# A hybrid decoder step on one core: sample states at six slots each, and three of their loads four slots apart

## Chip, cores and metric

The kernel runs on one NeuronCore of one Trainium2 chip. The metric is device time in microseconds of one execution; the time before is 3271.81 us, the median of 3 runs (3268.45 to 3281.53). The profile is of one further execution.

## What is computed

One inference step of a two-layer decoder trunk, for a prompt of 256 positions and 8 sample sequences of 8 new positions each, 320 rows in all, all in float32. Per layer, cut to what matters here:

```
h   = rms_norm(x) @ w_in                  # q, k, v | z | x, B, C | dt | pooled rows
mix = concat(stick_breaking_attention(q, k, v),   # samples: 2048 cached keys and values, in pages of 128
             rms_norm(ssd(x, B, C, dt, state) * silu(z)),
             multiscale_pool(pooled rows))
x   = x + mix @ w_out
x   = x + w_down(silu(conv(rms_norm(x) @ w_gate)) * (rms_norm(x) @ w_up))
```

For each sample sequence the state space part reads a state of 16 heads x 64 x 128 floats (512 KB), forms `y += C . state . exp(cum)`, and writes the new state `decay * state + sum(B x dt)`. The step also returns the new keys, values, states and histories.

## The kernel before

All five engines run their own hand-written programs, and semaphores join them. A layer has an input projection, a mix stage, an output projection and a feed-forward part; the projections are streams of float32 weights, split into a high and a low part on ScalarE and VectorE and multiplied three times on TensorE.

**The mix stage** is the part that the change touches. Its main work is the attention of the samples over cached keys and values: 128 key pages and 128 value pages of 256 KB in a layer. They come in chunks of eight pages, and the program of each engine runs over *slots*, one key page to a slot: 16 chunks of 8 slots, then 3 more chunks for what trails. In a slot pair TensorE transposes two key pages (`key_page`, L1375, matmuls at L1382), does the step of the even slot, applies two value pages of two chunks before (`value_page`, L1411, L1426), in the first and fifth slot of a chunk adds scores (`chunk_z`, L1385, L1394), and does the step of the odd slot. At the end of a chunk it transposes the softmax weights of the chunk before (`weights_T`, L1408). ScalarE and VectorE copy the transposed keys out in turn (`key_copy`, L936 and L2031), and between them form the weights: `chunk_logs` on ScalarE in the third slot of a chunk (L944), `chunk_argument` on VectorE in the sixth (L2044), `chunk_weights` on ScalarE in the seventh (L953, L955), with a table load whenever the function changes.

**The steps** fill in the state space and pooling work. The dictionary `MIX` (L93 to L108) is the order, written out by hand: slot number to step. `SLOT` is its inverse, and `USE` deals the steps in their order to two banks of PSUM (L112), so a new slot number alone changes no bank. For the sample states the steps are, for sequence i:

- `("T", i, h)`: TensorE transposes half h of the old state, as soon as it has landed (L1524 to L1528); ScalarE copies it out (L992).
- `("Y", i)`: TensorE multiplies the state with C (L1529 to L1536); VectorE adds it to y (L2139).
- `("N", i, h)`: TensorE forms the update (L1537 to L1545); VectorE adds it to the decayed state (L2147). The decay is GpSimd's (`state_decay`, L670), one slot behind `("T", i, 1)`.
- `("sum", 1)`: the mean square of y for its norm. `norm_y` on VectorE (L2176) multiplies y by z one slot behind the last Y, and after the sum the norm runs over the next 12 slots: the square root on ScalarE (L1021), the reciprocal, then eight tiles on VectorE, their high parts on ScalarE, their low parts on VectorE.

States 0 and 1 have their own slots; from state 2 on a loop gives each state five slots, in the order T, Y of the one before, T, N and N of the one before.

**The loads.** SyncE's queue carries the key pages: in its loop it waits until the page of a slot has been transposed, then issues the page eight slots on, into the same place of a ring of eight (L483 to L494). The state loads are issued from the same loop, at given slots (L495 to L502). There are four buffers for eight states. States 1 to 3 are loaded in one slot, three behind `("y", 2, 3)`, which stands in slot 56. A state i from 4 on is loaded three slots behind `("N", i - 4, 1)`, and `state_in` first waits for the store of the state whose buffer it takes (L479). While SyncE waits there, no key page is issued. GpSimd's queue carries the value pages and the stores of new states (`state_out`, L687, L690), one slot behind `("N", i, 1)`.

```python
                        if slot == SLOT["y", 1, 3] + 2:
                            state_in(0)
                        if slot == SLOT["y", 2, 3] + 3:
                            for i in range(1, 4):
                                state_in(i)
                        for i in range(4, NB):
                            if slot == SLOT["N", i - 4, 1] + 3:
                                state_in(i)
```

Of the kernel before, what the change touches and what calls it, by code (L numbers as in the profile page):

```python
# [72 lines left out]
for _t in PARTS:  # L73
# [30 lines left out]
for _i in range(2, NB):  # L104
    _s = 67 + 5 * (_i - 2)
    MIX.update({_s: ("T", _i, 0), _s + 1: ("Y", _i - 1), _s + 2: ("T", _i, 1), _s + 3: ("N", _i - 1, 0),
                _s + 4: ("N", _i - 1, 1)})
MIX.update({98: ("Y", 7), 99: ("N", 7, 0), 100: ("N", 7, 1), 101: ("sum", 1)})  # L108
SLOT = {step: slot for slot, step in MIX.items()}
assert len(SLOT) == len(MIX)  # L110
MIX_BANKS = (3, 7)
# [16 lines left out]
def build(nc, a, o):  # L128

    with ExitStack() as ctx:  # L130
# [247 lines left out]
        def stage(l, m):  # L378

            return l * MEETS + m  # L380
# [50 lines left out]
        def _(sync):  # L431
# [21 lines left out]
            for l in range(DEPTH):  # L453
                s_seq = views[l].s_seq
                if l == 0:
                    x_in(0)
                    for s in range(4):
                        unit(l, B_QKV, s, a["w_in"], 8 * (s % 2), 8, 256 * (s // 2))
                        if s == 0:
                            x_in(1)  # L460
                    sync.dma_start(pages[:], a["page_table"].rearrange("b p -> (b p)").unsqueeze(0)
                                   ).then_inc(pages_loaded, 16)
                    sync.wait_ge(pages_loaded, 16)
                with sync.Fori(0 if l else 1, 3) as i:
                    body(l, i + B_QKV, a["w_in"], 0, 8, i * 512, i * 512 + 256)
                with sync.Fori(0, 3) as i:
                    body(l, i + B_XBC, a["w_in"], 0, 8, i * 512 + XBC, i * 512 + (XBC + 256))
                with sync.Fori(0, 2) as i:
                    body(l, i + B_Z, a["w_in"], 0, 8, i * 512 + ZC, i * 512 + (ZC + 256))
                body(l, B_XP, a["w_in"], 0, 8, XPC, XPC + 256)  # L470

                def state_in(i):

                    if i == 0:
                        written(sync, l, "y", 1, 3)
                    elif i < 4:
                        read(sync, l, "y", 2, 3)
                    else:
                        sync.wait_ge(s_stored[i % 4], l * 32 + 16)  # L479
                    sync.dma_start(s_seq[i % 4][:], a["state_ssm"][l, i].rearrange("(j e) p n -> (e p) j n", e=2)  # L480
                                   ).then_inc(s_loaded[i % 4], 16)

                for q in range(CHUNKS):  # L483
                    for k in range(RING):
                        slot = RING * (q - 1) + k
                        if q == 0:
                            sync.wait_ge(lo_done, (l * BODIES + B_XP + 1) * 8 + 2 * (k // 4) + 2)
                        else:
                            sync.wait_ge(k_T, l * (CHUNKS * 8) + (slot + 1))
                        at_page = (q // 4 * 2 + k // 4) * PAGES + 4 * (3 - q % 4) + k % 4  # L490
                        page = sync.value_load(pages[0:1, at_page:at_page + 1], min_val=0,
                                               max_val=a["cache_k"].shape[1] - 1)
                        sync.dma_start(kring[:, k, :], a["cache_k"][l, page].rearrange("s h d -> s (h d)")
                                       ).then_inc(k_loaded[k], 16)  # L494
                        if slot == SLOT["y", 1, 3] + 2:  # L495
                            state_in(0)
                        if slot == SLOT["y", 2, 3] + 3:
                            for i in range(1, 4):
                                state_in(i)
                        for i in range(4, NB):  # L500
                            if slot == SLOT["N", i - 4, 1] + 3:
                                state_in(i)  # L502

                def out_unit(s, i):
                    unit(l, B_OUT if i is None else i + B_OUT, s, a["w_out"], 8 - 8 * (s % 2), 8,
                         (0 if i is None else i * 512) + 256 * (s // 2))

                def first_out(s):
                    unit(l, B_OUT, s, a["w_out"], (8, 8, 0, 0)[s], 8, 256 * (s % 2))

                sync.wait_ge(k_T, l * (CHUNKS * 8) + CHUNKS * 8 - 4)
                first_out(0)
                sync.wait_ge(k_T, l * (CHUNKS * 8) + CHUNKS * 8)
                first_out(1)
                sync.wait_ge(q_mm, l * GROUPS + GROUPS)
                sync.wait_ge(q_arg, l * CHUNKS + CHUNKS)
                first_out(2)
                for eng in ("pe", "dve", "pool"):
                    sync.wait_ge(at_stage[eng], stage(l, M_MIX))
                first_out(3)  # L520
                with sync.Fori(1, 4) as i:
                    for s in range(4):
                        out_unit(s, i)
                t0 = 0
                for part, tiles in enumerate(PARTS):
                    up, down = B_PART[part]
                    with sync.Fori(0, tiles // 2) as i:
                        body(l, i + up, a["w_gate"], 0, 8, i * 256 + t0 * P, i * 256 + t0 * P, a["w_up"])
                    if part == 2 and l + 1 < DEPTH:
                        body_done(sync, l, B_PART[1][1] + 3)  # L530
                        params_in(sync, l + 1)
                    with sync.Fori(0, 4) as i:
                        body(l, i + down, a["w_down"], t0, tiles // 2, i * 512, i * 512 + 256)
                    t0 += tiles

            for n in range(6):
                c, h = n // 2, n % 2
                T, cols = tokens(c)[1], slice(h * (D // 2), (h + 1) * (D // 2))
# [1112 lines left out]
        def _(dve):  # L1651
# [206 lines left out]
            for l in range(DEPTH):  # L1858
# [148 lines left out]
                for c in range(3):  # L2007
                    T = P if c < 2 else SAMP
# [167 lines left out]
                def norm_y(s):  # L2176

                    cols = slice(SEQ, TOK)
                    if s == SLOT["Y", NB - 1] + 1:
                        dve.tensor_tensor(y[:, :, cols], y[:, :, cols], z[:, :, cols], ALU.mult)  # L2180
                        dve.drain()
                        dve.tensor_tensor(z[:, :, cols], y[:, :, cols], y[:, :, cols], ALU.mult)
                        dve.drain()
                        dve.tensor_tensor(z[:, 0:4, cols], z[:, 0:4, cols], z[:, 4:8, cols], ALU.add).then_inc(y_sq_s, 1)
# [25 lines left out]
                for qn in range(CHUNKS + 3):  # L2210
                    for k in range(8):
                        slot = 8 * qn + k
# [210 lines left out]
```

## Time and profile before

| | |
|---|---|
| median of 3 runs | 3271.81 us (3268.45 to 3281.53) |
| the profiled execution | 3287.52 us |
| its span, first to last instruction | 3285.7 us |
| mean granted clock of TensorE | 0.985 of full speed |
| TensorE busy | 3180.7 us, 97% |
| VectorE, ScalarE, GpSimd busy | 1912.0, 1346.4, 410.4 us |

The mix stage lies at some 325 to 600 us in layer 0 and at 1935 to 2215 us in layer 1. In the rows below PE is TensorE, PEld its weight loads, DVE VectorE, ACT ScalarE, POOL GpSimd and SP SyncE; a bracket at the end of a timeline row is the idle time of the engine just before it and what ended that. A timeline row merges instructions of one line, so its duration covers them all, and the ends of successive rows overlap. PEclk is the granted clock as a share of 2.4 GHz. In slots of the mix stage: `("T", 0, 0)` in slot 55 is at 436.09 us, the boundary behind slot 63 at 452.15, and the last Y, slot 98, at 527.77.

### The profile page before, as it was taken

What the parts mean: (1) busy time and instruction counts of PE and PEld (TensorE: products, weight loads), DVE (VectorE), ACT (ScalarE), POOL (GpSimd) and SP (SyncE); (2) the same over time, 40 slices, a digit from 0 to 9 for tenths busy, and PEclk for the clock granted to TensorE, in tenths of its full rate; (3) what the DMA queues carried; (4) which work ended last, traced back from release to release, by engine and by line L of the source; (5) the groups of instructions that cost most, each with busy time, mean ns of one, the idle gap of its engine ahead of it and who ended that gap; (6) DMA issues with size and microseconds to landing.
All of it is one profiled execution on the core that took longest, in us unless ns stands there. A gap on an engine that the chain in (4) does not pass through costs nothing.

```text
span 3285.7 us, 62396 instructions
## 1 busy us (share of the span) xinstructions
PE 3180.7 (97%) x23776; PEld 3038.2 (92%) x23776; DVE 1912.0 (58%) x3339; ACT 1346.4 (41%) x1663; POOL 410.4 (12%) x513
## 2 busy tenths in 40 slices
PE   7999998999999999999999999979999999999998
PEld 7999676899999999999999987759999999999998
DVE  5574755466653665466756656555666546654664
ACT  4553665444433333233335546563444333333332
POOL 0000654220000000000200026532100000000002
PEclk9999999999999999999999999989999999999999
DMA  6433799744444444444544448985444444444443
GB/s 186 143 119 102 247 304 313 226 141 154 153 143 154 147 147 150 151 153 134 159 135 140 129 133 279 309 287 174 152 149 145 152 145 152 150 146 151 143 152 100
DMA packets 469101, 554.42 MB, mean 169 GB/s; under 512 B 20635, under 2 KB 414444, under 8 KB 468788
## 3 DMA queue, kind: packets, MB, share of 16 engines
q1 hardware_dynamic: 440275, 466.93, 44.3%
q0 software_dynamic: 26192, 84.73, 7.8%
q8 instruction: 117, 1.92, 0.2%
q10 hardware_dynamic: 2449, 0.27, 0.1%
q14 instruction: 68, 0.56, 0.0%
HBM read 535.50 MB, written 16.38 MB: 168 GB/s over the span
## 4 chain that ended last, share of the span: by engine, by line
PE 90%; DVE 2%; ACT 2%; DMA 2%; issue 1%; PEld 1%; DVEq 0%; ACTq 0%; SPq 0%; PEldq 0%; POOLq 0%; POOL 0%
PE ps L1157 26%; PE ps L1159 26%; PE ps L1158 26%; PE ps L1382 3%; PE ps L1394 1%; PE ps L1426 1%; PE ps L1544 1%; PE ps L1534 1%; DMA kring<-in_cache_k 1%; DMA vring<-in_cache_v 1%; PE ps L1471 1%; DMA raw<-in_w_out 0%; PE ps L1408 0%; ACT kT L941 0%; ACT L955 0%
## 5 line engine op out<-in xcount | busy, mean ns | idle before, releaser
L1657 DVE TENSOR_TENSOR wl<-raw,wh 128x1024 fp32r<-128x1024 f32 (+1 forms) x736 | 904.1, 1237 | 993.5 <-ACT wh L776 985.7
L776 ACT ACTIVATE wh<-raw 128x1024 fp32r<-128x1024 f32 (+1 forms) x736 | 764.9, 1041 | 1602.4 <-PE ps L1159 1592.8
L1157 PE MATMUL ps<-fh,wh 128*128 128x320 f32 x2816 | 870.6, 309 | 0.0
L1159 PE MATMUL ps<-fh,wl 128*128 128x320 f32 x2816 | 870.1, 309 | 0.0
L1158 PE MATMUL ps<-fl,wh 128*128 128x320 f32 x2816 | 870.1, 309 | 0.0
L1157 PEld LDWEIGHTS ps<-fh,wh 128*128 128x128 f32 x2816 | 528.6, 188 | 0.2
L1158 PEld LDWEIGHTS ps<-fl,wh 128*128 128x128 f32 x2816 | 528.6, 188 | 0.2
L1159 PEld LDWEIGHTS ps<-fh,wl 128*128 128x128 f32 x2816 | 528.6, 188 | 0.0
L1157 PE MATMUL ps<-hh,wh 128*128 128x320 f32 x1376 | 428.4, 311 | 5.6 <-DVE wl L1657 4.6
L1157 PE MATMUL ps<-ah,wh 128*128 128x320 f32 x1376 | 427.3, 311 | 0.0
L1159 PE MATMUL ps<-hh,wl 128*128 128x320 f32 x1376 | 426.1, 310 | 0.0
L1159 PE MATMUL ps<-ah,wl 128*128 128x320 f32 x1376 | 425.2, 309 | 0.0
L1158 PE MATMUL ps<-hl,wh 128*128 128x320 f32 x1328 | 411.2, 310 | 0.0
L1158 PE MATMUL ps<-al,wh 128*128 128x320 f32 x1328 | 410.3, 309 | 0.0
L1157 PEld LDWEIGHTS ps<-hh,wh 128*128 128x128 f32 x1376 | 259.3, 188 | 7.7 <-issue 5.1
L1157 PEld LDWEIGHTS ps<-ah,wh 128*128 128x128 f32 x1376 | 258.3, 188 | 1.6 <-issue 0.3
L1159 PEld LDWEIGHTS ps<-hh,wl 128*128 128x128 f32 x1376 | 259.2, 188 | 0.0
L1159 PEld LDWEIGHTS ps<-ah,wl 128*128 128x128 f32 x1376 | 258.3, 188 | 0.0
L1158 PEld LDWEIGHTS ps<-hl,wh 128*128 128x128 f32 x1328 | 250.3, 188 | 0.0
L1158 PEld LDWEIGHTS ps<-al,wh 128*128 128x128 f32 x1328 | 249.4, 188 | 0.0
L752 POOL DMA_DIRECT2D out_new_ffn_conv_prompt<-ftail x6 | 3.1, 523 | 1612.1 <-DVE ftail L1749 1612.1
L604 POOL DMA_DIRECT2D vring<-in_cache_v x256 | 139.4, 545 | 237.8 <-issue 131.4
(405 smaller groups left out, 3683.6 us busy)
## 6 DMA issues: line engine op xcount, KB each, us to landing
raw<-in_w_gate SPq DMA_DIRECT2D x88, 1024.0 KB, 5.1
raw<-in_w_up SPq DMA_DIRECT2D x88, 1024.0 KB, 5.1
raw<-in_w_in SPq DMA_DIRECT2D x72, 1024.0 KB, 5.2
kring<-in_cache_k SPq DMA_DIRECT2D x256, 256.0 KB, 4.6
vring<-in_cache_v POOLq DMA_DIRECT2D x256, 256.0 KB, 4.8
raw<-in_w_down SPq DMA_DIRECT2D x64, 1024.0 KB, 5.4
raw<-in_w_out SPq DMA_DIRECT2D x32, 1024.0 KB, 7.5
raw<-in_w_down SPq DMA_DIRECT2D x32, 768.0 KB, 4.6
```

The lines of the kernel that those rows point to most:

```text
L604: pool.dma_start(vring[:, k, :], a["cache_v"][l, page].rearrange("s h d -> s (h d)")).then_inc(v_loaded[k], 16)
L776: act.activation(wh[:, s % 2, half, :], raw[:, s, half, :], ACT.Copy).then_inc(hi_done, 1)
L1157: pe.matmul(out, wh[:, s % 2, kk, w], hi(row), start=first, stop=False)
L1158: pe.matmul(out, wh[:, s % 2, kk, w], lo(row), start=False, stop=False)
L1159: mm = pe.matmul(out, wl[:, s % 2, kk, w], hi(row), start=False, stop=last)
L1382: mm = pe.transpose(ps[4 + n % 2][:, j * P:(j + 1) * P], kring[:, k, j * P:(j + 1) * P], ident)
L1394: mm = pe.matmul(ps[q % 2][32 * j:32 * j + 32, :], qp[:, q // 4, bb, j, :], kT[bb][:, j, :], start=(bb == 0), stop=(bb == 1))
L1426: mm = pe.matmul(ps[6][32 * j:32 * j + 32, 0:P], wz[:, k // 4, k % 4, j, :], vring[:, k, j * P:(j + 1) * P], start=False, stop=last)
L1471: mm = pe.matmul(bank[:, i * T:(i + 1) * T], tk[0:T, 1, h:h + 1].broadcast_to([T, P]), le, start=True, stop=True)
L1534: mm = pe.matmul(bank[:, j * 16:(j + 1) * 16].rearrange("p (e t) -> p e t", e=2), sT[:, i % 2, j * P:(j + 1) * P], csS[:, 2 * j:2 * j + 2, ...
L1544: mm = pe.matmul(bank[:, j * NS:(j + 1) * NS], xw[0:SAMP, (4 * h + j) * P:(4 * h + j + 1) * P], bm[:, i % 2, h * NS:(h + 1) * NS], start=T ...
L1657: dve.tensor_tensor(wl[:, s % 2, half, :], raw[:, s, half, :], wh[:, s % 2, half, :].bitcast(F32), ALU.subtract).then_inc(lo_done, 1)
```

## The change

The slots of the steps from `("T", 1, 0)` on move, in the same order. `("T", 1, 0)` goes from 65 to 64. From state 2 on each state has six slots; the sixth is empty. The last Y goes from 98 to 107, the last N from 100 to 109, and the sum from 101 to 112. On SyncE, states 1, 2 and 3 are loaded in slots 59, 63 and 67 in place of all in 59. On VectorE a drain is added ahead of the product of y and z behind the last Y. The slots of the reloads and stores follow from the slots of N: state 4 is still reloaded in slot 64, states 5 to 7 in 77, 83 and 89 in place of 74, 79 and 84.

```diff
--- before.py
+++ after.py
@@ -100,12 +100,12 @@
        41: ("b", 2), 42: ("x", 2, 0), 43: ("x", 2, 1), 44: ("cum", 2),
        46: ("c", 2, 0), 47: ("c", 2, 1), 48: ("c", 2, 2), 49: ("c", 2, 3),
        51: ("y", 2, 0), 52: ("sum", 0), 53: ("y", 2, 1), 54: ("y", 2, 2), 55: ("T", 0, 0), 56: ("y", 2, 3),
-       57: ("T", 0, 1), 59: ("Y", 0), 60: ("N", 0, 0), 61: ("N", 0, 1), 65: ("T", 1, 0), 66: ("T", 1, 1)}
+       57: ("T", 0, 1), 59: ("Y", 0), 60: ("N", 0, 0), 61: ("N", 0, 1), 64: ("T", 1, 0), 66: ("T", 1, 1)}
 for _i in range(2, NB):
-    _s = 67 + 5 * (_i - 2)
+    _s = 70 + 6 * (_i - 2)
     MIX.update({_s: ("T", _i, 0), _s + 1: ("Y", _i - 1), _s + 2: ("T", _i, 1), _s + 3: ("N", _i - 1, 0),
                 _s + 4: ("N", _i - 1, 1)})
-MIX.update({98: ("Y", 7), 99: ("N", 7, 0), 100: ("N", 7, 1), 101: ("sum", 1)})
+MIX.update({107: ("Y", 7), 108: ("N", 7, 0), 109: ("N", 7, 1), 112: ("sum", 1)})
 SLOT = {step: slot for slot, step in MIX.items()}
 assert len(SLOT) == len(MIX)
 MIX_BANKS = (3, 7)
@@ -494,8 +494,8 @@
                                        ).then_inc(k_loaded[k], 16)
                         if slot == SLOT["y", 1, 3] + 2:
                             state_in(0)
-                        if slot == SLOT["y", 2, 3] + 3:
-                            for i in range(1, 4):
+                        for i in range(1, 4):
+                            if slot == SLOT["y", 2, 3] + 4 * i - 1:
                                 state_in(i)
                         for i in range(4, NB):
                             if slot == SLOT["N", i - 4, 1] + 3:
@@ -2177,6 +2177,7 @@
 
                     cols = slice(SEQ, TOK)
                     if s == SLOT["Y", NB - 1] + 1:
+                        dve.drain()
                         dve.tensor_tensor(y[:, :, cols], y[:, :, cols], z[:, :, cols], ALU.mult)
                         dve.drain()
                         dve.tensor_tensor(z[:, :, cols], y[:, :, cols], y[:, :, cols], ALU.mult)
```

## Rows read from the trace of the kernel before

**Rows 1.** the page: busy time and share of the span, by engine
```profile
PE 3180.7 (97%) x23776; PEld 3038.2 (92%) x23776; DVE 1912.0 (58%) x3339; ACT 1346.4 (41%) x1663; POOL 410.4 (12%) x513
```

**Rows 2.** waits of TensorE, layer 0, 436 to 583 us: total, times, longest
```profile
PE ps L1408 <- ACT wq L955: 8.1, 6, 1.6
PE ps L1382 <- ACT kT L941: 5.4, 4, 3.2
PE ps L1382 <- DMA kring<-in_cache_k: 3.5, 2, 3.1
```

**Rows 3.** the same of layer 1, 2048 to 2198 us
```profile
PE ps L1382 <- DMA kring<-in_cache_k: 3.8, 2, 3.4
```

**Rows 4.** timeline of SyncE, layer 0: start, us, line, transfers
```profile
443.75 6.28 SPq L480 DMA_DIRECT2D s_seq<-in_state_ssm  x3
450.79 7.26 SPq L493 DMA_DIRECT2D kring<-in_cache_k  x5
460.74 0.39 SPq L480 DMA_DIRECT2D s_seq<-in_state_ssm  x1
```

**Rows 5.** DMA issues at 443.75, 444.85, 450.79, 452.11, then all keys: us to landing
```profile
s_seq<-in_state_ssm SPq DMA_DIRECT2D x1, 512.0 KB, 8.8
...
s_seq<-in_state_ssm SPq DMA_DIRECT2D x1, 512.0 KB, 15.4
...
kring<-in_cache_k SPq DMA_DIRECT2D x1, 256.0 KB, 10.5
...
out_new_ssm_sample<-s_seq POOLq DMA_DIRECT2D x1, 512.0 KB, 8.6
...
kring<-in_cache_k SPq DMA_DIRECT2D x256, 256.0 KB, 4.6
```

**Rows 6.** all 16 state loads (L480)
```profile
DMA to landing us min/median/max: 4.1/7.1/15.4
```

**Rows 7.** timeline of TensorE, layer 0, around the second chunk boundary
```profile
452.15 0.66 PE L1408 MATMUL ps<-con,wq 128*128 128x128 f32 x4 [1.62 <-ACT wq L955]
...
455.05 0.66 PE L1528 MATMUL ps<-con,s_seq 128*128 128x128 f32 x4
...
461.31 0.66 PE L1382 MATMUL ps<-con,kring 128*128 128x128 f32 x4 [3.13 <-DMA kring<-in_cache_k]
...
462.82 3.14 PE L1534 MATMUL ps<-csS,sT 128*128 128x16 f32 x16
```

**Rows 8.** windows, layer 0: busy us by engine, then PEclk, DMA share, GB/s
```profile
460.00:465.00 5.00, 3.34 (x21) 3.10 (x21) 0.69 (x1) 1.98 (x4) 3.35 (x3) 0.81 1.05 370
465.00:470.00 5.00, 5.00 (x36) 3.24 (x36) 2.47 (x4) 0.24 (x1) 1.12 (x2) 0.50 0.97 322
...
530.00:535.00 5.00, 5.00 (x35) 4.20 (x27) 3.87 (x7) 1.98 (x3) 1.09 (x2) 0.64 0.96 341
535.00:540.00 5.00, 5.00 (x48) 3.10 (x50) 2.90 (x5) 0.48 (x1) 1.22 (x3) 0.68 0.57 192
...
555.00:560.00 5.00, 3.78 (x31) 3.03 (x29) 4.42 (x10) 4.40 (x9) 1.07 (x2) 0.53 0.75 235
```

**Rows 9.** the same view, layer 1
```profile
2075.00:2080.00 5.00, 4.54 (x28) 4.49 (x32) 0.86 (x2) 0.60 (x1) 0.65 (x1) 0.50 1.05 327
...
2145.00:2150.00 5.00, 5.00 (x33) 4.29 (x35) 3.77 (x7) 1.80 (x3) 1.09 (x2) 0.59 1.01 369
```

**Rows 10.** timeline of TensorE, layer 0, at the last state
```profile
527.77 1.86 PE L1534 MATMUL ps<-csS,sT 128*128 128x16 f32 x16
529.55 0.64 PE L1426 MATMUL ps<-vring,wz 128*32 128x128 f32 x16
530.13 1.16 PE L1544 MATMUL ps<-bm,xw 64*128 64x128 f32 x8
531.21 1.83 PE L1382 MATMUL ps<-con,kring 128*128 128x128 f32 x8
```

## The prediction, made before the changed kernel was run

> **What bounds the kernel now.** The page comes first: TensorE is busy 97% of the span, every other engine 58% or less [rows 1]. So a change to the order of the state steps pays only where TensorE now stands still or runs slowly. That leaves two views of the stretch that the change touches, slots 56 to 127 of the mix stage: TensorE's waits, and its granted clock.
>
> The waits there are of two kinds [rows 2]. 3.5 us in layer 0 are for key pages that have not landed, both of them in one place; layer 1 has the same two waits, 3.8 us [rows 3]. The others, 8.1, 5.4 and 0.8 us, are for ScalarE in the softmax of the attention: for the weights at the end of a chunk of eight slots, for a key copy that stands behind the logarithms, and for the copy of the turned weights. No row has TensorE waiting for a state.
>
> The late key pages are explained by SyncE's timeline [rows 4]. At 443.75 it issues three state loads of 512 KB in one go, and is held for 6.28 us by that. The next key page leaves at 450.79. The first state lands after 8.8 us, the third after 15.4, and the key page issued behind them after 10.5, where the median of all key pages is 4.6 [rows 5]. It lands at 461.26, and TensorE, which wanted it 3.13 us earlier, begins on it at 461.31 [rows 7].
>
> The clock falls right behind this wait. It is 0.81 and 0.50 in the two stretches after 460 us [rows 8] and 0.50 from 2075 us in layer 1 [rows 9]; 0.50 is the lower of the two levels, 1.2 GHz. The Y step at 462.82 then takes 3.14 us [rows 7] against 1.86 for another [rows 10]. A second fall lies at 530 to 540 us (0.64 and 0.68 [rows 8]; 0.59 from 2145 us in layer 1 [rows 9]) without any wait ahead of it: what TensorE did before was Y of the last state, value pages, an N step, and then the key pages at half speed [rows 10]. A third, 0.53 from 555 us [rows 8], follows the longest wait for a key copy, 3.2 us [rows 2], in the norm of y.
>
> **The change, part by part.**
>
> *Loads of states 1 to 3 apart.* No load is added or removed; two leave SyncE four and eight slots later. The key pages of slots 60 to 62 then stand behind one state instead of three. A state takes up to 8.8 us to land [rows 5], with a median of 7.1 [rows 6], so the page of slot 60, issued about 1.5 us after state 1, should be there by about 452 and is wanted at 458.2 (461.31 less 3.13 [rows 7]). The wait goes: 3.5 and 3.8 us, 7.3 in all.
>
> What is late next is the page of slot 65. In slot 64 SyncE still stops for the store of state 0 before it reloads that buffer (460.74 [rows 4]; the store leaves at 452.11 and lands 8.6 us later [rows 5]). Key pages 65 on, and now also state 3, queue behind this wait. With a store of about 7.4 us, an estimate (8.6 had the three loads beside it), and 1.2 us for the reload's own issue (460.74 against the store's landing at 460.7, then one more page), the page leaves at 460.7 and lands between 465.3, by the 4.6 of a key page, and 467.8, by the 7.1 of the state ahead of it [rows 5, 6]. TensorE wants it at the start of the next chunk. From the boundary at 452.15 [rows 7] it has eight bare slots of 1.08 us to go (priced below), three T, one Y, a softmax wait of 1.6 and half a pair of pages: 466.2. I take 0.5 us of waiting in each layer; the ends are 0 and 2.8, the second with TensorE a little sooner at 465.0. Net 7.3 less 1.0, **6.3 us**.
>
> *The clock after that wait.* Two stretches at 0.81 and 0.50 miss (0.19 + 0.50) x 5 us = 3.4 us of full clock [rows 8]. Not all of it is lost, since part is idle; I take 3.1 in each layer. Without a wait of 3 us it should not fall there, as the wait of 1.62 us at 452.15 has no fall behind it [rows 7]. **6.2 us**; the ends are 0 and 8.
>
> *Six slots to a state.* The work is the same: a state costs TensorE two T steps (0.66 each with their overlapping ends [rows 7]; I take 0.5), one Y of 1.78 (527.77 to 529.55) and two N of 1.08 (530.13 to 531.21) [rows 10], 4.9 us in all. From 452.15 to 527.77 lie slots 64 to 97 and about 1.4 us more: 75.6 us, less that, 3.5 of waiting and 3.1 of slow clock, is 67.6 for 34 slots, 2.0 each. They hold 14 T, 6 Y and 12 N, 30.6 us, so the bare slot is 1.08. At six slots to a state a slot is 1.9. No state was waited for at five, so wider room by itself saves nothing. It matters in three ways.
>
> First, the steps end in slot 109 instead of 100 and sum in 112 instead of 101, so other chunks stand without filling. A chunk that ends without steps waits 1.62 us at its boundary, as at 452.15 [rows 7]; that one stays. Of the 14.3 us of ScalarE's waits [rows 2] some 12.3 lie behind it. In their place I expect: 1.6 in the chunk of 64, where a single T stands between the scores and the last key pair, and its copy goes ahead of the logarithms on ScalarE; 0.5 at the boundary behind 87, whose last step is one N of 1.08; 0.1 behind 103, now filled by T and N; 1.6 behind 111, now bare; 3.2 and 1.4 in the chunk of 112, to which the square root and its tables move; and 3.0 in that of 120, where half of the norm's copies now stand beside the softmax. That is 11.4, **2.0 us** less over two layers; the norm's price may be off by 2 us in each, so the ends are a loss of 4 and a gain of 8.
>
> Second, every Y now stands in an odd slot, and so key pages follow it. At five slots four of the eight stood in even slots, with value pages behind; one alone, the last, was followed by value pages and N, and there the clock fell [rows 10]. That order is gone, and I take the second fall to go with it: (0.36 + 0.32) x 5 = 3.4 us at most [rows 8], 3.1 taken as above, in both layers **6.2 us**. The ends are 0 and 6.8.
>
> Third, GpSimd's stores and SyncE's waits for them come every six slots. That is 11.4 us instead of 10, so key pages behind each wait have more time, not less. Nothing.
>
> *T of state 1 one slot earlier; the drain.* State 1 leaves at 443.75 and T is due at about 453.6, which is 9.9 us against 8.8 for a load with two more behind it [rows 5]: nothing, and at most 5.5 if it took the 15.4 of the third. The drain is on VectorE, which is busy 58% [rows 1] and has no wait of TensorE behind it in that slot: nothing; if the cover were gone, well below 1 us.
>
> **Against the change** stands the plain view that a load should leave early. The rows show what early does here: three together kept TensorE waiting 3.13 us for something else [rows 7]. The Trainium skill (DMA: Bandwidth & Descriptors, section Rules for kernel authors) says to issue a DMA early, compute, and wait for it late. By that rule the two moved loads would be the loss, and the sum would end on the slow side, as in the last rival; the trace does not bear the rule out where one queue carries the loads and the key pages.
>
> **The sum.** 6.3 + 6.2 + 2.0 + 6.2 = 20.7 us. The profiled execution took 3287.5 us, of which 3285.7 are the span; it would take 3266.8. It lies 0.5% above the median of the runs, 3271.8 (3268.5 to 3281.5), and the saving, being waits and clock, carries over as it is: **3251 us**.
>
> **The rivals.**
>
> *The wait moves to the page of slot 65.* For it: SyncE stops there already at 460.74 for the store, and state 3 joins the queue. Against it: the store should land sooner with one state beside it. If the page is 2.8 us late in each layer, the clock falls again: (7.3 - 5.6) + 2.0 + 6.2 = 9.9 saved, **3262 us**. Chance 0.15.
>
> *The clock falls as often as before near the last states.* For it: the fall at 530 had no wait ahead of it, so its cause is my reading of one order of steps seen once in a layer. Then 6.3 + 6.2 + 2.0 = 14.5 less what the norm may cost more, about 2: 12.5 saved, **3259 us**. Chance 0.22.
>
> *The third fall goes too*, if the filled chunk of 104 and the norm's later place leave no wait of 3.2 us [rows 2]. Its stretch at 0.53 and the remainder behind it are priced like the second, 3.1 in each layer: 26.9 saved, **3245 us**. Chance 0.15.
>
> *Slower: the states come late.* One mechanism: with less room, T waits for its own load. The rooms are 9.9 us for state 1, about 10.5 for state 2 (issued near 451, wanted near 461.5), and about 9 for state 3 behind the store's wait. It decides at a landing of about 10 us. If each took the 15.4 of the third load, TensorE would wait 5.5 + 4.9 + 6.4 = 16.8 us in each layer, with two falls of the clock, 6.2 more; against 6.7 freed that is 16 in each layer, 32 slower: **3304 us**, and at 13 us of landing about 3290. Against it: 15.4 was the third of three in a row. Chance 0.05. This is also what the rule of the skill, read strictly, would make of it.
>
> **How the numbers follow.** The forecast keeps 0.43. About 0.5%, 16 us, is what a measurement of this kernel can tell from no change, so faster means below 3255.4. Of the forecast some 0.37 lies there, the third rival's 0.15 does, and 0.07 of the second's: 0.59. Slower is the last rival, 0.05. The rest is 0.36. The range goes from the third rival with the norm's gain, 3238, to the first with the norm's loss and some reload waits, 3267.
>
> **What would show it.** Right: no wait for kring near 461 us or under 1 us; landings of states 1 to 3 of 5 to 9 us each; granted clock at 1.00 from 455 to 530 us; no fall behind the last Y. T steps without DMA waits. Wrong: a wait for kring in slot 73, SyncE held by the store well past 461 us, T steps idle until s_seq lands, a new fall of the clock in the chunk of 112, or boundaries behind 111 and 119 with waits above 3 us.

## The result, and the profile of the changed kernel

The changed kernel takes 3263.34 us, the median of 15 executions (3252.05 to 3269.32), against 3274.49 us (3263.09 to 3286.90) for 15 of the kernel before beside it: ratio 0.997, 95% interval 0.9959 to 0.9981. That is 11 us less, 6 to 13 by the interval; 20.7 had been forecast. By the bound set in the prediction it is no change.

The two profiled executions tell another story: 3287.52 us before, 3266.74 after, 20.8 us apart, almost the forecast sum. That is no confirmation. The profiled execution of before took longer than any of the 15 that were run beside the changed kernel. The mean granted clock was 0.9855 in it and 0.9906 in the changed one; multiply the clock's shortfall from 1 by the span, and some 48 us of full clock are missing in the one, some 31 in the other. So some 17 of the pair's 20.8 us are clock. One execution of the kernel before, of 3481.6 us at a clock of 0.844, is in none of the means below.

TensorE's busy time fell with its clock, by 15 us [rows 1]:

```profile
PE 3165.6 (97%) x23776; PEld 3028.0 (93%) x23776; DVE 1911.1 (59%) x3339; ACT 1346.6 (41%) x1663; POOL 410.4 (13%) x513
```

The waits of TensorE in layer 0, 436 to 590 us (total, times, longest):

```profile
PE ps L1408 <- ACT wq L955: 5.8, 5, 1.6
PE ps L1382 <- ACT kT L941: 5.4, 3, 2.1
PE ps L1382 <- DMA kring<-in_cache_k: 3.8, 2, 3.3
...
PE ps L1408 <- DVE hl L2068: 1.1, 1, 1.1
```

The wait for key pages, 3.5 us in [rows 2], is still there in layer 0. In layer 1, which had 3.8 [rows 3], the same view has no row of it. The wait for a key copy is as long in all, with its longest at 2.1 in place of 3.2. SyncE's timeline in layer 0 shows where the key pages were lost this time (start, us, line, transfers):

```profile
451.62 0.54 SPq L480 DMA_DIRECT2D s_seq<-in_state_ssm  x1
453.85 0.34 SPq L493 DMA_DIRECT2D kring<-in_cache_k  x1
459.10 0.39 SPq L480 DMA_DIRECT2D s_seq<-in_state_ssm  x1
460.26 2.55 SPq L493 DMA_DIRECT2D kring<-in_cache_k  x3
462.85 0.65 SPq L480 DMA_DIRECT2D s_seq<-in_state_ssm  x1
464.28 0.60 SPq L493 DMA_DIRECT2D kring<-in_cache_k  x1
```

From 453.85 to 459.10 SyncE stands in slot 64 until the store of state 0 is done. Then it issues the reload of state 4, three key pages and state 3 within 5 us. Pages 76 and 77, issued behind state 3, land after 11.5 us, where the median of key pages in before is 4.6 [rows 5], and come late. TensorE's timeline, first at page 70 and then at pages 76 and 77:

```profile
461.41 0.85 PE L1382 MATMUL ps<-con,kring 128*128 128x128 f32 x6 [1.50 <-ACT kT L941]
...
475.89 0.66 PE L1382 MATMUL ps<-con,kring 128*128 128x128 f32 x4 [3.28 <-DMA kring<-in_cache_k]
477.06 1.11 PE L1382 MATMUL ps<-con,kring 128*128 128x128 f32 x4 [0.51 <-DMA kring<-in_cache_k]
```

The wait of 1.50 us at page 70 was forecast, and has no like in [rows 2]: in before, a T step stood in slot 67, and the late page 68 held TensorE back [rows 7]. The windows answer to [rows 8]; PEclk is the third number from the end:

```profile
475.00:480.00 5.00, 3.60 (x32) 2.97 (x36) 1.79 (x2) 1.20 (x2) 1.25 (x2) 0.66 1.04 386
...
530.00:535.00 5.00, 4.90 (x59) 4.05 (x60) 2.22 (x4) 3.75 (x7) 2.32 (x4) 1.00 1.02 376
535.00:540.00 5.00, 5.00 (x68) 3.79 (x59) 2.20 (x4) 2.99 (x4) 2.98 (x4) 1.00 0.96 314
```

The fall behind the late page is shorter (0.66 in one window, where [rows 8] has 0.81 and 0.50), and that behind the last Y (537.78 us here) is gone. The third fall, which [rows 8] has from 555 us on, at page 111, has no like at that page. Layer 0 has one later instead, in the chunk of 112, where the prediction had put a new fall among the signs of being wrong. It comes at page 118, behind a wait of 2.12 us for a key copy; layer 1 has none there.

```profile
558.03 1.56 PE L1382 MATMUL ps<-con,kring 128*128 128x128 f32 x8 [2.12 <-ACT kT L941]
```

```profile
555.00:560.00 5.00, 2.88 (x32) 1.64 (x24) 4.77 (x8) 4.87 (x9) 2.15 (x4) 0.84 0.95 338
560.00:565.00 5.00, 3.88 (x36) 3.09 (x32) 3.75 (x9) 3.74 (x8) 1.08 (x2) 0.50 1.00 362
```

Were these differences the change, or the execution? The experiments had to tell.

### The profile page after: what moved, and what is told of

Its sections match the earlier page's. It is cut to its first block, busy times and chain, and to the rows that moved or that the text cites. A ratio compares the mean times of both kernels' runs of the same rounds, so it can differ in the third digit from the quotient of the medians.

```text
span 3265.0 us, 62398 instructions
## 1 busy us (share of the span) xinstructions
PE 3165.6 (97%) x23776; PEld 3028.0 (93%) x23776; DVE 1911.1 (59%) x3339; ACT 1346.6 (41%) x1663; POOL 410.4 (13%) x513
## 4 chain that ended last, share of the span: by engine, by line
PE 90%; DMA 2%; DVE 2%; ACT 2%; issue 1%; POOL 1%; PEld 1%; DVEq 1%; POOLq 0%; ACTq 0%; PEldq 0%; SPq 0%
PE ps L1157 26%; PE ps L1159 26%; PE ps L1158 26%; PE ps L1382 2%; PE ps L1426 1%; PE ps L1394 1%; PE ps L1534 1%; PE ps L1544 1%; DMA vring<-in_cache_v 1%; DMA raw<-in_w_out 0%; PE ps L1408 0%; ACT L955 0%; PE ps L1471 0%; DMA kring<-in_cache_k 0%; PE ps L1528 0%
```

## The experiments

Medians are set against executions of the kernel before on the same chip, which had 3276.0, 3275.9 and 3273.3 us in the three groups (the first four, the next four, the last three). Theory A in the expectations is that of the prediction, with the corrections that each names.

| what runs | median, us (executions) | ratio to before, 95% interval |
|---|---|---|
| before again | 3273.8 (12) | 0.9993 (0.9974 to 1.0012) |
| room only: six slots, three loads together | 3261.2 (12) | 0.9959 (0.9945 to 0.9974) |
| loads apart only, five slots | 3276.5 (12) | 1.0005 (0.9987 to 1.0023) |
| changed, loads in 59, 61, 63 | 3263.6 (9) | 0.9965 (0.9951 to 0.9980) |
| before, last Y 99, sum 102 | 3267.4 (12) | 0.9970 (0.9951 to 0.9989) |
| before, sum alone to 112 | 3270.0 (12) | 0.9980 (0.9964 to 0.9995) |
| changed, loads in 59, 61, 63, reload of state 4 in 69 | 3258.7 (6) | 0.9939 (0.9916 to 0.9962) |
| changed, sum in 116 | 3261.3 (7) | 0.9949 (0.9927 to 0.9972) |
| changed, last Y in 106 | 3259.3 (6) | 0.9955 (0.9941 to 0.9969) |
| before, sum alone to 102 | 3265.4 (12) | 0.9972 (0.9957 to 0.9986) |
| four things together | 3259.3 (6) | 0.9948 (0.9930 to 0.9966) |

**The kernel before, again.** No edit.

> The kernel before, once more, unchanged. Theory A (the pair of profiles differs by more than the medians because the profiled execution of before had lost more clock than its usual one): the median stays near 3274, some 13 us under the first profile's 3287.5; a new profile shows the waits of TensorE in the mix stage as before (key pages 3.5 and 3.8 us, two waits each, in both layers) while the clock it lost in all differs from the 47.6 us of the first, some 30 to 45, and the difference of the two spans is mostly that of the clock lost. Rival B (the falls of the clock belong to the order of the work and come each time): the falls at 463 to 470, 531 to 538 and 555 to 562 us and their like in layer 1 are there again, each with 3.4 us lost, and the execution is again at 3285 or above.

Theory A held but for the waits: median 3273.8, and a profiled execution of 3270.2 us at a clock of 0.990, 17 us faster than the first profile of the same program. It misses 34 us of full clock where the first missed 48. Its waits for key pages, layers 0 and 1:

```profile
PE ps L1382 <- DMA kring<-in_cache_k: 3.1, 2, 2.7
...
PE ps L1382 <- DMA kring<-in_cache_k: 1.0, 1, 1.0
```

So even this wait differs from execution to execution. The timeline of TensorE at the last Y, to be set beside [rows 10], and two windows over it:

```profile
523.82 1.86 PE L1534 MATMUL ps<-csS,sT 128*128 128x16 f32 x16
525.61 0.65 PE L1426 MATMUL ps<-vring,wz 128*32 128x128 f32 x16
526.18 1.16 PE L1544 MATMUL ps<-bm,xw 64*128 64x128 f32 x8
527.27 1.09 PE L1382 MATMUL ps<-con,kring 128*128 128x128 f32 x8
```

```profile
525.00:530.00 5.00, 5.00 (x67) 4.33 (x70) 3.66 (x8) 2.98 (x4) 2.51 (x4) 1.00 0.98 305
530.00:535.00 5.00, 3.38 (x45) 2.14 (x33) 3.90 (x6) 2.56 (x4) 1.99 (x3) 1.00 0.97 345
```

Y, value pages, N, key pages, in the same order and with the same durations up to the keys, which take 1.09 us here and 1.83 in [rows 10]. There is no fall behind the last Y. Rival B, by which the order brings it each time, fails. The third fall of [rows 8] is there again, and behind the same wait at page 110. First the row of the first profile, then that of this one and its windows:

```profile
554.20 1.06 PE L1382 MATMUL ps<-con,kring 128*128 128x128 f32 x8 [3.24 <-ACT kT L941]
```

```profile
547.08 1.64 PE L1382 MATMUL ps<-con,kring 128*128 128x128 f32 x8 [3.25 <-ACT kT L941]
```

```profile
545.00:550.00 5.00, 2.65 (x24) 1.86 (x24) 3.44 (x6) 4.71 (x9) 0.54 (x1) 0.74 0.79 307
550.00:555.00 5.00, 4.51 (x44) 3.36 (x44) 3.87 (x9) 2.88 (x7) 1.08 (x2) 0.58 0.77 224
```

**The room alone.**

```diff
-                        for i in range(1, 4):
-                            if slot == SLOT["y", 2, 3] + 4 * i - 1:
+                        if slot == SLOT["y", 2, 3] + 3:
+                            for i in range(1, 4):
                                 state_in(i)
```

> The changed kernel with the three state loads together in slot 59, as before: the room alone. Theory A (the wait for key pages comes from three state loads issued ahead of the keys, so it needs the loads apart): TensorE waits 3 to 4 us for key pages in both layers again, at page 72 or 73, ends the chunk of slots 64 to 71 as late as before, and the median lies 3 to 6 us over the changed kernel's, at 3266 to 3270. Rival C (the wait came from the bunched transposes, and the room alone removes it): no wait for a key page over 1 us in either layer, and the changed kernel's median, 3263.

The waits came as theory A said, though at page 68 (2.8 and 2.9 us) and 69 rather than 72 or 73. Layers 0 and 1:

```profile
PE ps L1382 <- DMA kring<-in_cache_k: 3.3, 2, 2.8
...
PE ps L1382 <- DMA kring<-in_cache_k: 3.3, 2, 2.9
```

But the time is that of the changed kernel, so the number came as rival C said, though not by its mechanism. The same profile suggests the reason: with the page late, the wait of 1.50 us at page 70 does not occur in either layer. TensorE comes to page 70 after ScalarE is ready anyway. The changed kernel pays 1.50 there in both layers and 3.8 for pages 76 and 77; this one pays 6.6 for pages and nothing at page 70. The sums are alike: 6.8 and 6.6.

**The loads apart alone**: the kernel before with the loads in slots 59, 63 and 67, the reverse of the diff above with five slots kept.

> The kernel before with five slots for each state, and the loads of states 1 to 3 in slots 59, 63 and 67: the loads apart alone. Theory A: the wait for page 72 or 73 goes in both layers, but state 3 comes late: issued at the start of slot 67 with its landing 8 to 12 us behind, for a transpose in slot 72 some 10 us behind; TensorE waits 0 to 3 us for it or, as after, for key pages behind it. The median lies 0 to 6 us under that of before, 3268 to 3274. Theory D (the loads are the whole saving): 3263, as the changed kernel.

Nothing was gained, ratio 1.0005. Its profile has no wait for key pages in either layer, and in place of it waits for states, longest 2.7 us in layer 0 (the row) and 3.6 in layer 1:

```profile
PE ps L1528 <- DMA s_seq<-in_state_ssm: 3.9, 2, 2.7
```

Theory D falls. Here the rule that the prediction quoted from the Trainium skill (DMA: Bandwidth & Descriptors, section Rules for kernel authors), to issue a transfer early and wait for it late, shows its cost when broken, and the trace agrees: with five slots to a state, state 2, moved to slot 63, is waited for by 1.2 us in layer 0 and 3.6 in layer 1, and state 3, moved to slot 67, by 2.7 in layer 0.

**Two slots apart**: `4 * i - 1` becomes `2 * i + 1`, which puts state 3 ahead of the slot in which SyncE waits for the store.

> The changed kernel with the loads of states 1 to 3 in slots 59, 61 and 63, so that the third is issued ahead of the slot in which SyncE waits for the store of state 0. Theory A (the 3.8 us that TensorE still waits for pages 76 and 77 in layer 0 come from state 3's load, issued in a row with four key pages as soon as that store lets SyncE go): no wait for a key page over 1 us in either layer, state 3 landed by 465 us, 4 to 6 us less than the changed kernel with the fall of the clock behind that wait: 3258 to 3261. Rival E (whenever 1.5 MB of states go in among the keys some page is late): a wait of 2 to 4 us for a key page at slots 68 to 73 in place of it, and 3263 or up to 3267.

It came as rival E said: 3263.6, and a wait for page 73 of 2.4 us in layer 0 and 2.5 in layer 1. SyncE's timeline in layer 0:

```profile
446.01 0.43 SPq L480 DMA_DIRECT2D s_seq<-in_state_ssm  x1
448.25 0.34 SPq L493 DMA_DIRECT2D kring<-in_cache_k  x1
454.70 0.39 SPq L480 DMA_DIRECT2D s_seq<-in_state_ssm  x1
455.86 1.44 SPq L493 DMA_DIRECT2D kring<-in_cache_k  x2
```

State 3 is out at 446.01, but between 448.25 and 454.70 SyncE stands in slot 64 again, and page 73 leaves only at 455.86.

**The reload of state 4 in slot 69**, with the loads two slots apart:

```diff
                         for i in range(4, NB):
-                            if slot == SLOT["N", i - 4, 1] + 3:
+                            if slot == SLOT["N", i - 4, 1] + (8 if i == 4 else 3):
```

> The changed kernel with the loads of states 1 to 3 in slots 59, 61 and 63, and the reload of state 4 in slot 69 in place of 64, by when the store that it waits for is done, so that SyncE is not held among the keys. Theory A (the page wait of 2.4 us at page 73 in the run with slots 59, 61, 63 comes from SyncE being held at slot 64): page 73 is issued at its own time, by 452 us, no key page is waited for by over 1 us in either layer, and the median is 3 to 6 us under that run's 3263.6. Rival E (1.5 MB of states among the keys make some page late wherever they stand): 2 to 3 us of waits for a key page again, perhaps at another page, and 3262 to 3265.

Theory A held. The waits of this profile have no row for key pages in either layer, and the median is 4.9 us under that of the run before it in this text, though the intervals of the two overlap. (Page 73 is issued at its own time, right behind page 72, if later than the 452 us named: the whole chunk began 5 us later here.) The margin is thin: page 72, issued at 453.54, lands 12.2 us later and 0.06 us ahead of its use. With the hold of SyncE the page was late in both layers; without it, here and in the run of four things below, no layer of four waits over 0.4 us for any key page. So the hold was the cause of that wait, and the traffic of the states is nearly enough to bring it back. Against the changed kernel (0.9939, 0.9916 to 0.9962, beside 0.9959 to 0.9981) the intervals overlap; this is the fastest median here, not a separated one.

**The last Y in an odd slot**, in the kernel before:

```diff
-MIX.update({98: ("Y", 7), 99: ("N", 7, 0), 100: ("N", 7, 1), 101: ("sum", 1)})
+MIX.update({99: ("Y", 7), 100: ("N", 7, 0), 101: ("N", 7, 1), 102: ("sum", 1)})
```

The changed kernel's drain on VectorE, ahead of the product of y and z, comes with it.

> The kernel before with its last Y in slot 99, the last N in 100 and 101 and the sum in 102: five slots for each state, three loads together, but the last Y in an odd slot as in the changed kernel, so that no value pages stand between it and N. Theory A (the prediction's term d: the fall of the clock behind the last Y comes from the order Y, value pages, N): no fall in the 10 us behind the last Y in either layer, and a mean granted clock over the runs some 0.002 above that of before (6 us of 3270), 3268. Rival B (that fall is a chance of single executions, as the second profile of before and the run with the loads apart, which have none there, suggest): clock and median as before, 0.989 and 3274 to 3276.

It came out as theory A said, 3267.4 us and a clock of 0.9903 over its executions. By itself that would have passed for proof that the order matters. Two controls took the edit apart.

**The sum alone, one slot later**: `101: ("sum", 1)` becomes `102: ("sum", 1)`; Y and N stay.

> The kernel before with the sum alone one slot later, in 102, and the last Y and N where they were: the other half of the run with the last Y in 99, which lay 8.5 us under before. Theory A (that gain was mostly the order of Y, value pages and N): of it only the waits at pages 103 and 107 go (1.6 to 0.8 and 0.5 to 0 us a layer), some 3 us, 3272 to 3274, with the clock as in before. Rival H (it was the slot of the norm): 3266 to 3269 and the clock at 0.990.

Rival H held: 3265.4, all of the gain without the new order. The timelines of TensorE show how one step in another slot does that. First the kernel before in its second profile, then this one (L1553 is the sum, L1382 two key pages, L1408 the boundary behind slot 103):

```profile
530.81 1.10 PE L1553 MATMUL ps<-z,con 128*128 128x64 f32 x8
531.75 1.04 PE L1382 MATMUL ps<-con,kring 128*128 128x128 f32 x8
532.73 0.64 PE L1426 MATMUL ps<-vring,wz 128*32 128x128 f32 x16
534.99 0.66 PE L1408 MATMUL ps<-con,wq 128*128 128x128 f32 x4 [1.62 <-ACT wq L955]
```

```profile
534.01 1.09 PE L1382 MATMUL ps<-con,kring 128*128 128x128 f32 x8
534.94 1.00 PE L1553 MATMUL ps<-z,con 128*128 128x64 f32 x8
535.88 0.65 PE L1426 MATMUL ps<-vring,wz 128*32 128x128 f32 x16
537.30 0.66 PE L1408 MATMUL ps<-con,wq 128*128 128x128 f32 x4 [0.78 <-ACT wq L955]
```

In slot 101 the sum goes ahead of the chunk's last two key pages. Their copy on ScalarE waits for them, and the weights of the chunk stand behind that copy. So 0.94 us of TensorE's work pushes the weights back by as much, and TensorE then waits 1.62. In slot 102 the sum stands behind those pages and fills the wait. From the last Y to page 110 it is 21.2 us here, in both layers, and 23.3 and 23.2 in the second profile of before: 4.1 us less in two layers. The median gained 7.9; the interval reaches down to 4.6, so whether more than this order is in it stays open. The drain, which the run before this one had and this one has not, shows no price: the ratios are 0.9970 and 0.9972.

**The changed kernel with its last Y in 106**, so that value pages stand between Y and N again:

```diff
-MIX.update({107: ("Y", 7), 108: ("N", 7, 0), 109: ("N", 7, 1), 112: ("sum", 1)})
+MIX.update({106: ("Y", 7), 107: ("N", 7, 0), 108: ("N", 7, 1), 112: ("sum", 1)})
```

> The changed kernel with the last Y in slot 106 and the last N in 107 and 108, so that value pages stand between the last Y and N again; the sum stays in 112. Theory A, as corrected by the profiles so far (this order brings the fall of 3.4 us behind the last Y, but in some executions only: 3 of 8 layers with the last Y in 98, none of 10 with it in 107): the same waits as the changed kernel, the fall there in none, one or both layers of the profile, the clock over the runs some 0.001 lower, 3264 to 3268. Rival B (the order does nothing): the clock and the median of the changed kernel, 0.9916 and 3261 to 3265.

3259.3, a clock of 0.9913 over its executions, no fall behind the last Y in either layer. The median lies below what either side had forecast, and far from theory A's 3264 to 3268: the order of Y, value pages and N costs nothing that can be measured here. That it never brings a fall is not shown. At three layers in ten, two layers would be free of it about every other time (0.7 x 0.7), and the price would be some 2 us, less than the interval is wide.

**The sum alone to slot 112**, in the kernel before.

> The kernel before with the sum alone moved from slot 101 to 112, where the changed kernel has it: states at five slots, loads together. Theory F (a good part of the saving is that the norm's twelve slots no longer meet the softmax of the chunks of slots 96 to 111): in each layer the waits of TensorE at pages 103, 105, 107 and 110 (1.6, 0.8, 0.5 and 3.2 us in before) go, those of 118 and 119 grow from 2.5 to about 4, some 4 us less a layer, and the median 6 to 9 us under before, 3266 to 3270, with the clock up by about 0.001. Rival G (the copies of the states make the softmax late, wherever the norm is): the waits at pages 103 to 111 stay, and the median is within 3 us of before.

The median fits theory F, its details do so in part. At page 110 the wait falls from 3.25 to 1.06 us and those at 105 and 107 go, but the 1.62 at the boundary behind 103 stays, that behind 111 grows to 1.62, and 118, 119 and 126 grow from 3.5 to 5.95 together. With the long wait at page 110 the fall there is gone too, in both layers; this is layer 0:

```profile
541.21 1.06 PE L1382 MATMUL ps<-con,kring 128*128 128x128 f32 x8 [1.06 <-ACT kT L941]
```

```profile
540.00:545.00 5.00, 2.32 (x33) 1.77 (x30) 2.83 (x4) 3.58 (x5) 2.53 (x5) 1.00 0.98 363
545.00:550.00 5.00, 5.00 (x74) 3.68 (x71) 1.24 (x3) 3.66 (x7) 1.24 (x4) 1.00 1.04 393
```

Layer 1 shows once more a fall without a wait, behind the last Y at 2133.39:

```profile
2135.00:2140.00 5.00, 5.00 (x41) 4.32 (x41) 4.09 (x8) 2.56 (x4) 1.84 (x3) 0.70 0.94 339
2140.00:2145.00 5.00, 5.00 (x52) 2.84 (x50) 3.05 (x5) 0.73 (x2) 0.62 (x2) 0.61 0.70 247
```

Layer 0 of the same execution, with the same order, has none. Over the five profiles with the last Y in 98 it is 3 layers of 10.

**The changed kernel with the sum in 116.**

> The changed kernel with the sum in slot 116 in place of 112: only the norm's twelve slots move. Theory F: the waits at pages 118 and 119 (4.1 us) shrink towards the 2.5 us that before has there, and waits of some 6 us as in slots 103 to 110 of before come up in the chunk of slots 120 to 127, so 2 to 4 us more a layer, 3267 to 3271. Rival G: no difference over 2 us from the changed kernel, 3261 to 3265.

Theory F fails here: 3261.3, and no new waits. The wait at page 118 goes (2.1 us), that at 119 is 2.6. Moving the norm by four more slots brings back nothing of what it cost at slot 101, so the theory's reason, that the norm meets the softmax of a chunk, is not borne out.

**Four things together**: loads in 59, 61 and 63, the reload in 69, the sum in 116, and

```diff
-    _s = 70 + 6 * (_i - 2)
+    _s = 67 + 6 * (_i - 2)
```

with the last Y in 105 and N in 106 and 107.

> The changed kernel with four things: loads of states 1 to 3 in slots 59, 61 and 63; the reload of state 4 in slot 69; the six slots of each state begun at 67 in place of 70, with the last Y in 105 and N in 106 and 107; and the sum in 116. Theory A: no key page is waited for by over 1 us; the wait of 1.5 us at page 70, which the copies of ScalarE set once TensorE is no longer late there, goes too, as the transposes of slot 67 fill it, the waits at 118 and 119 come to 2.6 us in place of 3.2 to 4.2: 2 to 5 us a layer less than the changed kernel in waits, 3252 to 3258. Rival I (work moved ahead makes the next chunk's softmax wait by as much): waits of 1.5 us at pages 78 or 87 in its place, and 3258 to 3262, as the run with the later reload.

Rival I, in kind and in number: 3259.3. The waits in layer 0:

```profile
PE ps L1408 <- ACT wq L955: 11.1, 8, 2.6
PE ps L1382 <- ACT kT L941: 1.8, 1, 1.8
...
PE ps L1382 <- DMA kring<-in_cache_k: 0.6, 2, 0.3
```

The wait at page 70 is gone and key pages hardly count, but TensorE waits more often for the weights: 1.0 us at the boundary behind 79 and 1.6 behind 103 are new, at other places than the rival had named.

## Where the prediction was right and where it failed

What the change does can be read from many executions. Time multiplied by the granted clock is what an execution would take at full clock if TensorE set its whole length. For 84 executions of before, spread over the three groups, the mean is 3275.4 us at a clock of 0.98913, so 3239.8 at full clock and 35.6 lost; for the 15 of the changed kernel 3263.2 at 0.99160, so 3235.8 and 27.4 (the means are known to about 1 us each). The change is worth 4 us of waits and order and some 8 of clock. The 8 is loose, as the executions of before that ran beside the changed kernel have no clock on record, and the three groups lose 36.6, 37.3 and 32.7: it may be 5 to 10. The forecast had 8.3 and 12.4.

The clock's part can be split by place. A stretch at 1.2 GHz loses half its length; summed over both layers, from page 64 of the mix stage on, the mean of the profiles is:

| where the clock fell | profiles | us lost |
|---|---|---|
| pages 67 to 77: five slots, three loads together | 5 | 5.5 |
| the same: the changed kernel's loads, six slots | 3 | 4.0 |
| behind the last Y: Y in slot 98 | 5 | 2.0 |
| the same: Y in any other slot | 8 | 0 |
| pages 109 to 111: a wait of over 3 us at page 110 | 5 | 6.1 |
| the same: no such wait | 8 | 0 |
| pages 112 to 126: five slots | 6 | 0.3 |
| the same: six slots | 7 | 3.2 |

That is some 14 us with five slots and 7 with six, so most of the 8 is found in these four places.

*The wait for the key pages goes, 6.3 us*: half right. That three loads in a row made them late is shown (rows of before, and the run with the room alone). But the wait moved behind the reload's wait for the store, the mechanism of the first rival, at page 76, behind state 3, rather than at page 73, that of slot 65. For page 76 this is read from SyncE's timeline; at page 73 the runs with loads two slots apart, with and without the hold, show it. It is also not a constant. With five slots and three loads together the two layers paid 7.3 and 4.1 us in the two profiles of before, and 2.2, 4.2 and 6.2 with the last Y or the sum moved; with the loads of the changed kernel they paid 3.8, 0 (sum in 116) and 2.6 (last Y in 106). In the mean that is 4.8 and 2.1 us, and the 2.7 gained are given back at page 70 (1.50 in each layer), which the prediction had in another term. The loads apart brought nothing: the run without them is as fast.

*The clock behind that wait, 6.2 us*: the size was off. The forecast priced one execution, and took no fall at all for the changed one. By the table it cost 5.5 in the mean with five slots and three loads together, and 4.0 with the changed kernel's loads: 1.5 gained. The clock still fell behind pages 70 to 77:

```profile
2070.00:2075.00 5.00, 4.39 (x36) 3.87 (x40) 1.52 (x4) 2.90 (x6) 0.54 (x1) 0.66 1.06 362
```

That is layer 1, which has no wait for a key page; what stood ahead of it there is the 1.50 at page 70 and 0.65 at the boundary behind 71. (1 - 0.66) x 5 is 1.7 us a layer, the same as in layer 0, against 3.4 in the windows of [rows 8]: half.

*The softmax and the norm, 2.0 us*: right in its places and near in size. Measured were 1.50 at page 70, 0.53 behind 87, nothing behind 103 and 1.62 behind 111, where 1.6, 0.5, 0.1 and 1.6 stood; the chunks of 112 and 120 cost 3.2 and 3.4 in layer 0 and 4.2 and 3.4 in layer 1, for 4.6 and 3.0. The sums are 10.3 in layer 0 and, with 0.65 more at the boundary behind 71, 11.9 in layer 1, for 11.4. What was missed is how dear slot 101 had been for the sum: a step ahead of the last key pages lengthens TensorE's own wait. That part can be had in the kernel before by moving one step one slot: 3234.8 at full clock and 30.8 lost, against 3240.8 and 32.7 for before beside it. So that one step gains as much at full clock as the whole change, and the two are not told apart by their ratios (0.9957 to 0.9986, and 0.9959 to 0.9981).

*The second fall goes with the order, 6.2 us*: this step failed. The fall had been seen in both layers of one execution and was taken for a property of the order. It comes in 3 of 10 layers with the last Y in 98, in none of the two with it in 106, which have the same order, and in none of 14 with another; and the run that seemed to confirm it (last Y in 99) owed its gain to the sum. The term is 2.0 us by the table, in place of 6.2. Whether the order has any part in the three falls stays open.

*The saving carries over from the profiled execution to the median*: this step failed too. It holds for waits that are there each time; it did not hold for a clock whose loss was 48 us in the profiled execution and 36 in the mean one. The prediction had seen that its profile lay 0.5% above the median and did not ask what the excess was made of.

The first rival's 3262 is near the 3263.3 measured, but by chance: it kept the 6.2 us of the second fall. The second rival, that the clock falls as often as before near the last states, was right about the reason to doubt, but in the changed profiles no fall came there; it was before that had fewer of them than its profile showed. The third rival, that the third fall goes too, was half right, and the sum left its place out: the fall at pages 109 to 111 cost 6.1 us in the mean where the long wait stood ahead of it, and is gone, but in the six-slot kernels 3.2 are lost further on, behind the waits at pages 118 and 119. That is some 3 us gained, more than either fall that the sum had counted. The slow rival did not come true at six slots: the waits of the changed profile, in both layers, have no row for a state. At five it did in part.

What stays open is how far the clock follows the waits. Of the ten layers with a wait of 3.1 to 3.3 us at page 110, nine have a fall that begins at pages 109 to 111. Of the 16 without it, six-slot kernels and before with the sum in 112, none has one; in the run of four things, layer 1 falls right where page 112 begins. So the fall goes with that wait, but all but one of the kernels without it have six slots too, and a wait is not needed: three falls had none. Why a wait of some 2 us at page 118 or 119 brings a fall in 8 of 14 layers and not in the others is not shown.

## What to carry to other kernels

Price a fall of the clock by how often it comes, not by one profile: take a second profile of the kernel before, or at least compare the profiled execution's clock with that of the others. When a wait is removed, look at what stood behind it covered: here 1.5 us a layer at page 70 came out in the six-slot kernel as its late page 68 went. And a filler step belongs behind the last work that the waiting engine needs, not ahead of it; one slot for one step of 0.94 us gained 7.9 us of median, of which the profiles account for 4.1, where the whole change gained 11.

## What was not expected of the hardware

The granted clock fell to 1.2 GHz while TensorE was busy 5.00 of 5.00 us, without a wait ahead of it in the timeline, and in another execution of the same program it did not. This is layer 0 of the first profile of before, behind the last Y; the second profile has 1.00 there.

```profile
532.00:537.00 5.00, 5.00 (x37) 3.42 (x36) 4.21 (x7) 0.60 (x1) 0.66 (x2) 0.50 0.92 325
```

The time of this kernel on one core spreads from 3263 to 3289 us over 12 executions of one program, and the clock from 0.992 to 0.987 with it. Transfers are as uneven: the waits for key pages took 3.8 us in layer 1 of one execution [rows 3] and 1.0 in that of another.
